# First sequence's keys transposed in the last attention step; prologue, page sets and buffers rearranged

## The edit

The four transposes of the first sequence's keys go from the prologue into `last_step`, between the prompt's matmuls, with their copies to SBUF on ACT and DVE; for that `kp` and the sample buffers get places of their own and `qz`, `qbd` are filled before the last output is split. In `last_step` the silu of the last pair moves from before the step to behind the last exponential on ACT, the turned weights of block 2 are copied by ACT alone, and the order of transposes and copies differs. The prologue computes the first sequence's logits first; sums over the new tokens of all sequences become four reductions on DVE and one matmul instead of eight. The last sequence's values are loaded into the first set of keys, its keys ahead of the values of the sequence before it, and the inputs of the next stage once all keys are transposed.

```diff
+        at_s = [at[0]]
...
+        ats = [area]
+        kpage1 = place("kpage1", [P, PAGES, D], F32, ats)
+        vpage1 = place("vpage1", [P, PAGES, D], F32, ats)
...
+        ats = [q_at]
         qz = place("qz", [P, NP, QZ], F32, ats)
...
         ws_n = place("ws_n", [NS, NH, NS], F32, ats)
...
+        absz_b = place("absz_b", [P, PAGES * P], F32, ats)
+        relz_b = place("relz_b", [P, PAGES * P], F32, ats)
         wts_b = place("wts_b", [P, PAGES, P], F32, ats)
...
+        sp_rows = place("sp_rows", [NS, P], F32, ats)
...
+        qbd = place("qbd", [P, NP, 2, NS], F32, [sumsq_at])
...
-        SET = [0, 2, 1, 0, 2, 1, 0, 1]
-        TURN = [0, 0, 0, 1, 1, 1, 2, 2]
-        assert len(SET) == NB
+        vpage.append(kpage[0])
+        K_SET = [0, 2, 1, 0, 2, 1, 0, 1]
+        K_TURN = [0, 0, 0, 1, 1, 1, 2, 2]
+        V_SET = [0, 2, 1, 0, 2, 1, 0, 3]
+        V_TURN = [0, 0, 0, 1, 1, 1, 2, 0]
...
             next_keys(6)
             next_values(5)
+            next_keys(7)
             next_values(6)
-            next_keys(7)
+            sp.wait_ge(keyed, (NB - 1) * KEYS)
+            load_values(7)
             load(w_out_b_v[:, :, AHEAD_O * P:(AHEAD_O + 1) * P])
-            next_values(7)
-            sp.wait_ge(zrow_full, NB)
+            sp.wait_ge(keyed, NB * KEYS)
             embed_inputs(1)
             for n in range(AHEAD_O + 1, KT):
                 load(w_out_b_v[:, :, n * P:(n + 1) * P])
...
             pool.wait_ge(acc_read, ACC_S + 2)
-            pool.wait_ge(o_lo, NP)
             pool.memset(qbd[:, :, :, :], 0.0).then_inc(qbd_set, 1)
...
-            pool.memset(sp_rows[:, :, :], 0.0).then_inc(rows_zeroed, 1)
...
             queries(0)
+            pool.wait_ge(o_lo, NP)
+            pool.wait_ge(kv_out[0], 16 * NP)
+            pool.wait_ge(kv_out[1], 16 * NP)
+            pool.wait_ge(qz_set, 4)
+            pool.memset(sp_rows[:, :], 0.0).then_inc(rows_zeroed, 1)
...
+            def silu_pair(i, par):
+
+                act.wait_ge(acc_read, accs.now(2))
+                nc.scalar.activation(silu_g[:, par, :], gb_r[:, 0:TP], ACT.Silu)
+                nc.scalar.activation(silu_s[:, sl(i), :].rearrange("p a t -> p (a t)"), gb_r[:, TP:T], ACT.Silu)\
+                    .then_inc(sg_ready, 1)
+                exp_and_log()
...
+                if not last:
+                    silu_pair(i, par)
+
+            def keys_out(b, two):
+
+                act.wait_ge(keyed, b * KEYS + two + 1)
+                nc.scalar.activation(kp[:, 2 * two:2 * two + 2, :], acc[1][:, :, :], ACT.Copy).then_inc(keys_act, 1)
+
+            def both_turned(j, z):
+                w = (j + 1) * P
+                erd.step()
+                act.wait_ge(w_turned, erd.now())
+                nc.scalar.activation(wts_t[j % 2][:, :, 0:w], z[:, :, 0:w], ACT.Copy).then_inc(wt_act, 1)
 
             def last_step():
 
-                for j in range(QB):
-                    if j < QB - 1:
-                        logs(j + 1, NP - 1, z_last)
-                    if j == 1:
-                        opair.step()
-                        out_hi(NP - 2)
-                    weights(j, NP - 1)
-                    turned_weights(j, z_last)
+                logs(1, NP - 1, z_last)
+                weights(0, NP - 1)
+                turned_weights(0, z_last)
+                logs(2, NP - 1, z_last)
+                opair.step()
+                out_hi(NP - 2)
+                weights(1, NP - 1)
+                logs(3, NP - 1, z_last)
+                turned_weights(1, z_last)
+                weights(2, NP - 1)
+                keys_out(0, 0)
+                both_turned(2, z_last[2])
+                weights(3, NP - 1)
+                silu_pair(NP - 1, 1)
+                keys_out(0, 1)
+                turned_weights(3, z_last)
                 opair.step()
                 out_hi(NP - 1)
...
-            keys_out(0, 0)
-            keys_out(0, 2)
+            act.wait_ge(bias_in, 16 * PAGES)
+            logs_b(0)
             act.wait_ge(xs_done, 1)
             nc.scalar.activation(as_n[:, :, :], xs_n[:, :, :], ACT.Abs).then_inc(act_step, 1)
             logs_s(as_n[:, :, :])
-            act.wait_ge(bias_in, 16 * PAGES)
-            logs_b(0)
             keys_out(1, 0)
             act.wait_ge(ds_done, 1)
             nc.scalar.activation(ws_n[:, :, :], xs_n[:, :, :], ACT.Exp).then_inc(exps_done, 1)
+            weights_b(0)
             keys_out(1, 2)
-            weights_b(0)
...
-            def values(j, par):
+            def values(j, par, by_act=False, ahead=0):
                 vrd.step()
                 pe.wait_ge(wt_act, vrd.now())
-                pe.wait_ge(wt_dve, vrd.now())
+                if not by_act:
+                    pe.wait_ge(wt_dve, vrd.now(-ahead))
...
                 turn_weights(0, z_last[0])
                 values(0, par)
                 logits(3, par, z_last[3], -2)
+                turn_weights(1, z_last[1])
                 turn_sample(kts, 0)
-                turn_weights(1, z_last[1])
                 values(1, par)
+                keys(0, 0)
                 turn_sample(kts, 1)
                 turn_sample(vts, 0)
                 turn_weights(2, z_last[2])
-                values(2, par)
                 turn_sample(vts, 1)
+                values(2, par, True)
+                keys(0, 1)
                 turn_weights(3, z_last[3])
-                values(3, par)
+                keys(0, 2)
+                values(3, par, False, 1)
+                keys(0, 3)
+
+            def keys(b, two):
+
+                if two == 0:
+                    pe.wait_ge(k_in[K_SET[b]], (K_TURN[b] + 1) * (16 * PAGES))
+                by_act = two < 2 if b == 0 else two % 2 == 0
+                before = two % 2 if b == 0 else 2 * b + two // 2
+                if before > 0:
+                    pe.wait_ge(keys_act if by_act else keys_dve, before)
+                t = acc[1 if by_act else 0]
+                for m in range(2):
+                    for g in range(PAGES):
+                        mm = pe.transpose(t[:, m, g * P:(g + 1) * P],
+                                          kpage[K_SET[b]][g][:, (2 * two + m) * P:(2 * two + m + 1) * P], ident[:, :])
+                mm.then_inc(keyed, 1)
...
-            for two in range(KEYS):
-                keys(0, two)
+            pe.wait_ge(turn_read, 2 * NP + 4)
+            logits_s(0)
...
             pe.matmul(zb[0][0:NS, :], ident_b[0:NS, 0:NS], unseen_n[:, :, :, :], start=False, stop=False,
...
                       skip_group_check=True).then_inc(afters_done, 1)
             pe.wait_ge(rows_set, PAGES)
-            for b in range(NB):
-                mm = pe.matmul(zb[1][:, b:b + 1], sp_rows[:, b, :], ones[0:NS, 0:1], start=True, stop=True,
-                               skip_group_check=True)
-            mm.then_inc(sums_full, 1)
+            pe.matmul(zb[1][:, 0:NB], sp_rows[:, :], blockdiag[:, :, 0], start=True, stop=True).then_inc(sums_full, 1)
...
+            def keys_out(b, two):
+
+                dve.wait_ge(keyed, b * KEYS + two + 1)
+                dve.tensor_copy(kp[:, 2 * two:2 * two + 2, :], acc[0][:, :, :]).then_inc(keys_dve, 1)
...
                 suffix_sums(2, z_last)
+                turned_weights(1, z_last)
                 turned_sample(ks_nat, 0)
-                turned_weights(1, z_last)
                 out_low(NP - 2)
                 relu_z(3, NP - 1, z_last)
                 turned_sample(ks_nat, 1)
                 suffix_sums(3, z_last)
                 turned_sample(vs_nat, 0)
-                turned_weights(2, z_last)
                 turned_sample(vs_nat, 1)
+                erd.step()
+                keys_out(0, 2)
                 turned_weights(3, z_last)
+                keys_out(0, 3)
                 out_gated(par)
                 out_low(NP - 1)
...
             dve.wait_ge(kv_out[0], 16 * NP)
             dve.wait_ge(kv_out[1], 16 * NP)
-            keys_out(0, 1)
-            keys_out(0, 3)
+            dve.wait_ge(bias_in, 16 * PAGES)
+            relu_b(0)
             dve.wait_ge(zs_full, 1)
             dve.tensor_tensor(xs_n[:, :, :], z, bc, ALU.add).then_inc(xs_done, 1)
+            scan_b(0)
             dve.wait_ge(xs_done, 1)
-            dve.wait_ge(logs_done, 1)
+            dve.wait_ge(logs_done, 2)
             dve.scalar_tensor_tensor(sp_n[:, :, :], xs_n[:, :, :], 0.0, as_n[:, :, :], ALU.max, ALU.add)\
                 .then_inc(softs_done, 1)
             dve.wait_ge(softs_done, 1)
             dve.wait_ge(rows_zeroed, 1)
             for j in range(PAGES):
-                dve.tensor_copy(sp_rows[:, :, j * QZ:j * QZ + NH].rearrange("p b (h q) -> p b h q", q=NQ),
-                                sp_n[:, j * NQ:(j + 1) * NQ, :].rearrange("p h (b q) -> p b h q", q=NQ))\
-                    .then_inc(rows_set, 1)
-            keys_out(1, 1)
+                dve.tensor_reduce(sp_rows[:, j * QZ:j * QZ + NH].rearrange("p (h q) -> p h q", q=NQ),
```

(100 more changed lines are left out.)

6 lines of the change are left out of this document (removed).

## The computation

```python
z = einsum('bqhd,bkhd->bhqk', q, k) * scale + bias
mask = (k_pos[None, :] < pi[:, None])[None, None]
log_1mb = where(mask, log_sigmoid(-z), 0.0)
after = cumsum(log_1mb, axis=3, reverse=True) - log_1mb
w = where(mask, exp(log_sigmoid(z) + after), 0.0)
o = einsum('bhqk,bkhd->bqhd', w, v)
```

## Where the time went without the edit

| what | value |
|---|---|
| median of 3 runs | 1030.73 us (1030.55 to 1038.58) |
| profiled execution, its own time | 1031.56 us |
| its span | 1029.8 us |
| mean granted TensorE clock | 0.982 |
| TensorE busy, whole span | 977.2 us (95%) |
| VectorE, ScalarE, GpSimd busy | 608.8, 428.7, 234.6 us |
| last attention step | 785.9 to 814.3 us |
| prologue up to the first turned weights | 814.3 to 831.1 us |
| loop over the sequences | 831.1 to about 901 us |

### One profiled run, no edit

One profiled execution on the slowest core, in us unless ns is written; L12 is line 12 of the kernel. 1 busy time (PEld: TensorE's weight loads), 2 busy tenths in 40 slices (PEclk: granted clock), 3 DMA queues, 4 the chain that ended last, 5 costly groups with the idle time before them and its releaser, 6 DMA issues.

```text
span 1029.8 us, 19811 instructions
## 1 busy us (share of the span) xinstructions
PE 977.2 (95%) x7832; PEld 905.8 (88%) x7832; DVE 608.8 (59%) x834; ACT 428.7 (42%) x647; POOL 234.6 (23%) x198
## 2 busy tenths in 40 slices
PE   5999999999999999999999999999997799799996
PEld 5898999999999999999988988888886566399996
DVE  6545455443334444665667788788867676466634
ACT  5111134333113333342235765676677455332411
POOL 2000005521002222433642222222100100024231
PEclk8999999999999999999999999999998799899998
DMA  9422213222322215222222232222214799722202
GB/s 255 120 83 62 81 42 103 81 78 86 93 82 82 76 46 144 82 81 83 62 65 79 67 91 70 81 61 83 80 41 160 262 404 390 258 72 84 62 1 87
DMA packets 148270, 111.31 MB, mean 108 GB/s; under 512 B 3970, under 2 KB 138258, under 8 KB 148114
## 3 DMA queue, kind: packets, MB, share of 16 engines
q1 hardware_dynamic: 148210, 110.49, 34.4%
HBM read 103.53 MB, written 6.95 MB: 107 GB/s over the span
## 4 chain that ended last, share of the span: by engine, by line
PE 88%; DVE 5%; ACT 2%; issue 1%; DMA 1%; SPq 1%; POOL 1%; DVEq 0%; POOLq 0%; ACTq 0%
PE acc L1233 70%; PE ob_pair L1467 2%; PE ob_pair L1396 2%; PE zb_pair L1358 1%; PE acc L1543 1%; PE acc L1453 1%; PE acc L1442 1%; PE ob_pair L1557 1%; PE zb_pair L1442 1%; PE zb_pair L1453 1%; DVE vt L1782 1%; PE ob_pair L1420 1%; DMA kpage<-in_cache_k_dram 1%; PE acc L1248 1%; DVE absz_b L2088 1%
## 5 line engine op out<-in xcount | busy, mean ns | idle before, releaser
L1233 PE MATMUL acc<-act_hi,w_hi 128*128 128x272 f32 x1904 | 403.2, 293 | 9.2 <-DVE act_lo L1703 4.7
L1233 PE MATMUL acc<-act_hi,w_lo 128*128 128x272 f32 x1904 | 394.1, 288 | 0.0
L1233 PE MATMUL acc<-act_lo,w_hi 128*128 128x272 f32 x1904 | 393.5, 288 | 0.0
L1233 PEld LDWEIGHTS acc<-act_hi,w_hi 128*128 128x128 f32 x1904 | 298.7, 189 | 14.7 <-issue 10.0
L1233 PEld LDWEIGHTS acc<-act_lo,w_hi 128*128 128x128 f32 x1904 | 299.8, 189 | 0.0
L1233 PEld LDWEIGHTS acc<-act_hi,w_lo 128*128 128x128 f32 x1904 | 298.1, 189 | 0.0
L881 ACT ACTIVATE w_hi<-raw 128x1024 fp32r<-128x1024 f32 x120 | 125.3, 1048 | 151.6 <-PE acc L1233 146.2
L1674 DVE TENSOR_TENSOR w_lo<-raw,w_hi 128x1024 fp32r<-128x1024 f32 x120 | 160.2, 1335 | 9.7 <-ACT w_hi L881 8.2
L719 POOL TENSOR_TENSOR raw<-raw,cols 128x1024 f32<-128x1024 f32 x32 | 70.0, 2191 | 155.0 <-DMA raw<-in_w_kv_dram 81.7
L786 POOL TENSOR_TENSOR u_r<-u_r,s_t 128x544 f32<-128x544 f32 x16 | 36.3, 2267 | 221.2 <-DVE s_t L1877 221.2
L1952 DVE TENSOR_TENSOR_SCAN absz<-relz,absz 128x128 f32<-128x128 f32 (+3 forms) x64 | 69.8, 1131 | 2.1 <-ACT absz L1055 2.1
(11 more groups left out here) (244 smaller groups left out, 1172.7 us busy)
## 6 DMA issues: line engine op xcount, KB each, us to landing
raw<-in_w_in_a_dram SPq DMA_DIRECT2D x48, 512.0 KB, 3.9
kpage<-in_cache_k_dram SPq DMA_DIRECT2D x32, 512.0 KB, 6.5
vpage<-in_cache_v_dram SPq DMA_DIRECT2D x32, 512.0 KB, 6.2
raw<-in_w_out_a_dram SPq DMA_DIRECT2D x16, 512.0 KB, 4.2
raw<-in_w_ple_gate_dram SPq DMA_DIRECT2D x16, 512.0 KB, 3.9
raw<-in_w_kv_dram SPq DMA_DIRECT2D x16, 512.0 KB, 3.8
raw<-in_w_in_b_dram SPq DMA_DIRECT2D x16, 512.0 KB, 4.0
raw<-in_w_out_b_dram SPq DMA_DIRECT2D x8, 512.0 KB, 7.9
```

The lines of the kernel that those rows point to most:

```text
L1233: mm = pe.matmul(t[:, c, 0:TH], wt[:, s, kt, :], xt[:, kt, c * TH:(c + 1) * TH], start=start and kt == kts[0] and wt is w_hi and xt is xh, ...
```

## Forecast, written ahead of the run

ScalarE and VectorE were taken to pace the last attention step, TensorE the prologue behind it, and transfers to cap the rest. Prologue minus 4 and awaited keys minus 1 gave minus 5: 1025.8 us, range 1022.0 to 1029.6.

## Timing with the edit

New time over old: 1.0053, so slower.

The changed kernel takes 1038.34 us (median of 20 runs, 1033.89 to 1042.47), the kernel before in 20 runs beside it 1033.34 us (1030.55 to 1041.44). The ratio is 1.0053, 95% interval 1.004 to 1.0065: slower by half a per cent. Each kernel's executions spread with the mean granted clock that they got, which is part of the story: it averages 0.9758 over the 20 runs of the changed kernel, and 0.9801 over 35 runs of the kernel before, taken beside the first four experiments. The profiled execution took 1039.23 us, with a span of 1037.5 us.

What follows compares the result with a forecast made beforehand.

Steps and rivals of the forecast that it cites:

- within 1%: Whole kernel: the time stays within 1% of the kernel before, chance 0.93; faster by over 1% 0.05, slower 0.02.
- I expect the step to end within 1 us of 814.3, with the keys done: Last attention step: it ends within 1 us of 814.3, with the first sequence's key pieces done inside it.
- Idle time of TensorE: Last attention step: four key pieces, about 4.5 us, leave the prologue and fall into TensorE's idle time.
- The silu's earlier place: Head of the last attention step: moving the silu off it lets the first logs start about 2.3 us earlier.
- about 13 us instead of 16.8: Prologue to the first turned weights: some 12 us of chain behind the last key copy (1.2 us); minus 4 us.
- the chain of the new tokens: Prologue: logs, softplus, row sums and exponentials need some 12 us behind the last key copy, against 10.4 of TensorE work.
- The term that held: Last sequence: its keys, loaded ahead of the values, are no longer awaited (1.04 us); minus 1 us.
- The way to the other side: Last step into prologue: silu holds the last values, gaps keep TensorE's clock near half, work stretches some 6 us; near 1032.

Runs made afterwards that it cites:

- the first four experiments: Changed kernel with gaps filled with transposes, 1037.75 us; key work behind the attention's chain, 1035.23; prologue in the order of before, 1036.82; keys back in the prologue, 1034.30.

## Review

### Why the prediction was wrong

The prediction had 1025.8 us, 5 us less than the kernel before; the change made it 5.0 us slower (1038.34 against 1033.34 us, ratio 1.0053, interval 1.004 to 1.0065). It counted from 1030.73 us, the median of three runs, so that 2.6 us of the miss are the starting point and 10 the change. The time did stay within 1%, as was thought likeliest, but on the other side.

**Main cause.** The first sequence's keys, transposed ("turned") inside the last attention step, cost there more than they save behind it, and TensorE then runs part of the prologue, the start of the sample attention behind the step, at half clock. With the keys alone put back at the head of the prologue, and all else as changed, the kernel takes 1034.30 us (ratio 1.0009, interval 0.9989 to 1.0029). The loss has two parts. With the key work still in the step, but queued behind the attention's own work, it takes 1035.23 us; with the order as changed, but unread products to keep TensorE busy in the step's last gaps and behind it, 1035.82 us; with both, 1033.87 us (0.9995, interval 0.998 to 1.0011), and the loss is gone within the noise.

**The step that failed first: "I expect the step to end within 1 us of 814.3, with the keys done".** The step grew by 3.2 us, from 27.64 us (first logits to the end of the last values) to 30.88. Idle time of TensorE was counted as free. But the pieces stood ahead of the attention's own work in the queues: the first held back a transpose of the new tokens' keys, for whose copy VectorE waited 3.27 us ahead of the scan of block 3; the second stood before the turning of the last weights, which began 3.5 us after they were ready; the third's copy stood on VectorE ahead of the turned weights that the last values wait for. Against the kernel with the keys put back, whose step takes 25.63 us, these three places cost 2.1, 1.8 and 1.4 us. With the pieces behind the attention's own work the step takes 26.87 us. The granted clock, which the prediction quoted, was not applied to the pieces: at 0.50 the first two took 1.97 us each, not 1.0; the last two, at full clock, 1.04 and 1.09. The Trainium skill, page "TensorE: Matmul & The Clock Gate", section "Architectural detail: the array is 16× 32×32, not 1× 128×128", says that ScalarE and VectorE take their queues strictly first in, first out; VectorE's 3.27 us agree, since the scan's own logs had ended at 800.24 and it started at 805.08, behind the copy.

**The silu's earlier place held.** The silu was moved off the head of the step, to let the first logs start about 2.3 us earlier. They began 0.91 us after the first logits, where before they began 3.13 after: 2.2 us gained. The scan, waiting behind the sample copy, gave it back.

**The prologue: "about 13 us instead of 16.8".** From the last values to the first turned weights it took 18.50 us, before 16.72. About 3.2 of the 18.50 came from half clock (keys 3.46 instead of 1.97, new values 3.67 instead of 1.99), so that an estimate at full clock is near 15.3: still 2 more than the sum. The last key copy ended 2.3 us behind the last values, not 1.2, and the chain behind it took about 13 us without the half clock, not 12. The turned weights and the next logits, at half clock too, lost 1.8 us more.

That the chain of the new tokens would set the end was right, but with the first sequence's logits put ahead of it, it could not start earlier. TensorE began the new tokens' logits 4.27 us behind the last values, where before, behind the four key pieces, it had been 4.41; what the keys left free went to waiting for the last key copy and to the first logits. Then TensorE waited 2.41 us for the softplus, which before had cost no wait. With the new tokens first again their logits began 0.96 us behind the last values and the softplus was awaited for 1.47 us, but the clock fell all the same, and the time of 1036.82 us isn't clear of the changed kernel.

**The term that held.** TensorE's wait of 1.04 us for the last sequence's keys is gone, since they are loaded ahead of the values.

**The way to the other side was named, with half of its mechanism.** The prediction had near 1032 us, with the silu holding the last values and gaps keeping the clock near half into the prologue. A stretch at half clock came, but not from the step on: the granted clock was 1.00 from 814 to 830 and fell after that. The silu didn't hold: ScalarE had copied its turned weights at 815.27, VectorE, after its key copy, at 817.36.

**What stays open.** Filling the gaps with transposes of the identity (4.5 us of them) left the mean clock at 0.9758, longer and whole products (8.2 us) brought it to 0.9809. Whether kind or length decides wasn't separated, nor why the clock falls in some executions of each kernel and not in others. What logits first is worth alone is not clear of the noise, and the new tokens first together with the key work behind the attention's own was not run. That with the keys put back the kernel is no faster than before (2.0 us less in the step, 3.7 us more behind it) is read from one execution of each.

### What to carry to other kernels

Idle time on one engine is room for work only at places in its queue where nothing of the critical chain (the work that sets the end) stands behind; put guest work behind the instruction that releases the chain, on every engine that touches it, copies too. Price it at the clock that this stretch is granted. When work leaves the head of a stage, ask whether the stage's longest chain can now start earlier; if something else takes the place ahead of it, nothing is won. Work taken out of a dense stretch can leave a chain of small waits, and then both the saving and the clock are lost: read the windows behind the place that was emptied as carefully as the place that was filled.

### What the runs showed of the hardware

The mean granted clock varied between executions of one kernel, and the time with it: of 35 runs of the kernel before, 12 at 0.983 or 0.984 took 1030.34 to 1033.26 us and 5 at 0.976 took 1036.43 to 1039.72. Only 2 of 20 runs of the changed kernel reached 0.981, none more. In the profiled execution of the changed kernel TensorE's granted clock was 1.00 from 824 to 830 us, where it was busy 3.38 of 6.00 us; it fell to half (1.2 of 2.4 GHz) between 830 and 832 and stayed so until about 841 us, although TensorE was busy 6.00 of 6 us from 832 to 838. The Trainium skill, page "TensorE: Matmul & The Clock Gate", section "Part 1: The HAM clock gate (the "warmup" mystery)", says that the hardware lets the array run at full rate by how busy it has lately been; that products in the gaps raised the mean clock agrees with it. That transposes in the same gaps did not is not explained by that sentence.

A single execution can mislead by nearly as much as the whole change. Behind the loop over the sequences, the kernel with the keys put back and the one with the key work behind the attention's own run the same code. From the end of the loop's last instruction on TensorE this took 128.7 us in the one profiled execution, at a granted clock of 0.98, and 133.3 us in the other, at 0.93.
